# Twelve modulation loads moved from SyncE's queue to GpSimd's queue

**Trace summary.** How to read it: one execution, slowest core, us unless ns; L and a number is a source line. 1 busy time by engine, 2 the same in 40 slices (tenths; PEclk the granted TensorE clock), 3 DMA queues, 4 the chain that set the end, 5 groups by cost and what they waited for, 6 DMA issues and landing times.

```text
span 1824.7 us, 22554 instructions
## 1 busy us (share of the span) xinstructions
PE 1727.2 (95%) x9080; PEld 1435.1 (79%) x9080; DVE 986.7 (54%) x1248; ACT 686.7 (38%) x1010; POOL 340.5 (19%) x227
## 2 busy tenths in 40 slices
PE   8899999988988999889999999999999999999998
PEld 2688788888988956567888888887888788888886
DVE  2644439777687566757544444346446744444232
ACT  2443523333322276733433333232223244343321
POOL 3047303443143054512000000110002100000000
PEclk9899899999999867999999999999999899999999
DMA  8326440110111023032223322321322122332221
GB/s 335 114 79 193 110 150 24 47 47 24 47 47 47 1 92 115 24 93 88 74 92 102 105 89 84 107 90 48 109 98 93 46 93 92 97 109 88 87 85 65
DMA packets 153918, 161.14 MB, mean 88 GB/s; under 512 B 11383, under 2 KB 151144, under 8 KB 152680
## 3 DMA queue, kind: packets, MB, share of 16 engines
q1 hardware_dynamic: 153344, 159.74, 27.1%
q10 hardware_dynamic: 488, 0.18, 0.0%
HBM read 157.81 MB, written 2.10 MB: 88 GB/s over the span
## 4 chain that ended last, share of the span: by engine, by line
PE 83%; DVE 9%; ACT 3%; issue 2%; POOL 2%; DMA 0%; SPq 0%; DVEq 0%; ACTq 0%; POOLq 0%
PE ps L483 17%; PE ps L485 17%; PE ps L484 17%; PE ps L724 4%; PE ps L745 3%; PE ps L750 3%; ACT mod_raw_c L1131 1%; PE ps L834 1%; PE ps L538 1%; PE ps L851 1%; PE ps L873 1%; PE ps L808 1%; PE ps L852 1%; PE ps L853 1%; DVE w_lo L1423 1%
## 5 line engine op out<-in xcount | busy, mean ns | idle before, releaser
L1423 DVE TENSOR_TENSOR w_lo<-w_raw,w_hi 128x2048 fp32r<-128x2048 f32 x100 | 234.1, 2342 | 485.3 <-ACT w_hi L1077 485.3
L483 PE MATMUL ps<-h_hi,w_hi 128*128 128x512 f32 x968 | 380.2, 393 | 2.1 <-DVE w_lo L1423 2.1
L484 PE MATMUL ps<-h_lo,w_hi 128*128 128x512 f32 x968 | 379.3, 392 | 0.0
L485 PE MATMUL ps<-h_hi,w_lo 128*128 128x512 f32 x968 | 378.7, 391 | 0.0
L1077 ACT ACTIVATE w_hi<-w_raw 128x2048 fp32r<-128x2048 f32 x100 | 191.2, 1913 | 309.7 <-PE ps L485 272.3
L483 PEld LDWEIGHTS ps<-h_hi,w_hi 128*128 128x128 f32 x968 | 183.2, 189 | 40.5 <-DVE w_lo L1423 2.6
L485 PEld LDWEIGHTS ps<-h_hi,w_lo 128*128 128x128 f32 x968 | 183.3, 189 | 38.8
L484 PEld LDWEIGHTS ps<-h_lo,w_hi 128*128 128x128 f32 x968 | 183.3, 189 | 37.7
L1956 POOL TENSOR_TENSOR mod_raw_c<-mod_raw_c 128x1024 f32<-128x1024 f32 (+2 forms) x84 | 132.4, 1576 | 170.8 <-ACT mod_raw_c L1131 166.2
L2013 POOL TENSOR_TENSOR sum_acc_y<-sum_acc_y,sum_y 128x512 f32<-128x512 f32 x18 | 27.0, 1501 | 592.6 <-ACT sum_y L1307 592.6
L483 PE MATMUL ps<-mid_hi,w_hi 128*128 128x512 f32 x338 | 132.9, 393 | 0.0
(11 more groups left out here) (337 smaller groups left out, 2920.5 us busy)
## 6 DMA issues: line engine op xcount, KB each, us to landing
w_raw<-in_ffn_w_up SPq DMA_DIRECT2D x44, 1024.0 KB, 5.1
mod_raw_c<-in_mod_w SPq DMA_DIRECT2D x28, 1024.0 KB, 5.3
w_raw<-in_ffn_w_down SPq DMA_DIRECT2D x16, 896.0 KB, 4.7
mod_raw_e<-in_mod_w SPq DMA_DIRECT2D x12, 1024.0 KB, 5.3
w_raw<-in_sc_w_in SPq DMA_DIRECT2D x12, 1024.0 KB, 5.2
w_raw<-in_hyb_w_in SPq DMA_DIRECT2D x9, 1024.0 KB, 7.9
mod_raw_a<-in_mod_w SPq DMA_DIRECT2D x8, 1024.0 KB, 16.0
w_raw<-in_ffn_w_down SPq DMA_DIRECT2D x8, 1024.0 KB, 5.0
```

The source lines that it names most:

```text
L483: mm(dst, hi, xh[:, k0 + k, :], start=first and k == 0, stop=False)
L484: mm(dst, hi, xl[:, k0 + k, :], start=False, stop=False)
L485: i = mm(dst, lo, xh[:, k0 + k, :], start=False, stop=last and k == nk - 1)
L1423: V.tensor_tensor(wlo[s][:, :], raw[s][:, :], f32(whi[s][:, :]), ALU.subtract).then_inc(sem("w_lo"), 1)
```

**Timings so far.**

| | before |
|---|---|
| median of three runs | 1811.05 us (1810.21 to 1824.25) |
| profiled execution, time | 1826.54 us |
| profiled execution, span | 1824.7 us |
| PE busy | 1727.2 us (95%) |
| DVE busy | 986.7 us (54%) |
| ACT busy | 686.7 us (38%) |
| POOL (GpSimd) busy | 340.5 us (19%) |
| q1, SyncE's queue | 159.74 MB |

**Reference program.**

```python
mod = jnp.split(silu(c) @ mod_w[layer] + mod_b[layer], 6, axis=-1)
h = modulate(rms_norm(x, norm_mix_pre[layer]), mod[0], mod[1])
p = h @ w_in          # hybrid input projection
...
x = x + mod[2] * rms_norm(y, norm_mix_post[layer])
```

**Change tried.** The twelve loads leave SyncE's program. GpSimd issues the first two when `h` is complete, the event on which SyncE waited for them before, and each further one right behind the additions of the pair that held the slot. The consumers, the slots and the semaphores stay as they were.

```diff
-            def load_early(j):
-
-                if j == 0:
-                    sp.wait_ge(sem("h"), 2 * KC)
-                elif j >= 2:
-                    sp.wait_ge(sem("mod_acc"), acc_c(j - 2))
-                sp.dma_start(mraw_e[j % 2][:, :, :], mod_source(j)).then_inc(sem(f"mod_e{j % 2}"), 16)
...
-                for j in early_at(u - 2):
-                    load_early(j)
...
-            for u in range(U_WOUT - 2, U_WOUT + 2):
-                for j in early_at(u):
-                    load_early(j)
...
             pool.wait_ge(sem("h"), KC)
+            def load_early(j):
+
+                if j >= 2:
+                    pool.wait_ge(sem("mod_acc"), acc_c(j - 2))
+                pool.dma_start(mraw_e[j % 2][:, :, :], mod_source(j)).then_inc(sem(f"mod_e{j % 2}"), 16)
+
+            pool.wait_ge(sem("h"), 2 * KC)
+            load_early(0)
+            load_early(1)
             for j in range(EARLY):
                 mod_parts(j)
+                if j + 2 < EARLY:
+                    load_early(j + 2)
```

More of the change, by code:

```diff
@@ L212, in u_count, with mod_source @@
             return (s * (LEVELS - 1) + l) * 2 + d + 1
+        def mod_source(j):
+            layer, part = divmod(8 + j, MODS // 2)
+            return A["mod_w"][layer].rearrange("(k p) n -> p k n", p=P)[:, :, part * UW:(part + 1) * UW]
         def mod_block(i, lag):
@@ L352, in _ @@
             sp.dma_start(vrow[V_CCTX:V_CCTX + KC, 0, :], A["c_ctx"].rearrange("(c p) -> c p", p=P)).then_inc(sem("c_in"), 16)
-            def mod_source(j):
-                layer, part = divmod(8 + j, MODS // 2)
-                return A["mod_w"][layer].rearrange("(k p) n -> p k n", p=P)[:, :, part * UW:(part + 1) * UW]
-            def load_early(j):
-                if j == 0:
-                    sp.wait_ge(sem("h"), 2 * KC)
-                elif j >= 2:
-                    sp.wait_ge(sem("mod_acc"), acc_c(j - 2))
-                sp.dma_start(mraw_e[j % 2][:, :, :], mod_source(j)).then_inc(sem(f"mod_e{j % 2}"), 16)
             def load_mod_pair(j):
```

**After the run.** Run time went up by 0.8%.

The changed kernel took 1829.08 us (median of 13 runs, 1821.01 to 1839.20) against 1814.03 us before in the same comparison: a ratio of 1.008, 95% interval 1.0052 to 1.0109, about 15 us slower. The two profiled executions hide this: their spans are 1824.7 us before and 1825.9 us after, because the one of before was granted a lower mean TensorE clock over its span, 0.958 against 0.963 of full speed (between 600 and 800 us, far behind the change, 0.81 against 0.87), and runs of one kernel differ by over 10 us with that share.

What follows compares the result with a forecast made beforehand. TensorE was taken to bound the stretch, with 6.2 us of waits from SyncE's held queue; some 3 us back at best against 3 to 8 us of GpSimd issues gave about 2 us slower, 1813 us, range 1804 to 1832.

Steps and rivals of the forecast that it cites:

- the sum: Weight splits and GpSimd issues: some 3 us back at best against 3 to 8 us of issues, about 0 to 5 us slower.
- an issue of 5 us on GpSimd: Danger on GpSimd: some 10 us more for each two pairs, pairs lagging by over 20 us, about 1833 us.
- its 6.2 us of waits: TensorE between 95 and 260 us: 4.5 us for ScalarE's squares and 1.7 us for a low split.
- SyncE's held queue: SyncE's second pair load waits for GpSimd to free the slot; two issues span 6.83 us before a weight load leaves.
- The predicted gain of some 3 us at best: TensorE's waits: about 2 us of the 4.5 come back, and the 1.7 mostly.
- its loads leave at the same moments as before: Pair loads: addition, load, product, addition keep their timing, but each load costs GpSimd an issue in line with its additions.
- an issue costs 1 to 2 us: GpSimd, an assumption: three or four issues in line before the late pairs cost 3 to 8 us.
- the low split of unit 8 would start about 2 us earlier: VectorE: the low split moves only from 181.53 to about 179.6, behind its odd pair's product, which ends at 179.57.
- lagging pairs would hold ScalarE and VectorE: With issues of 5 us, pairs lag over 20 us at the last units; products in program order hold TensorE: about 1833 us.

**Why the prediction was right on the band and too small in the size.**

In this part a weight unit is 1 MB of projection weights and a pair 1 MB of modulation weights. The ring is the round of one of the two pair slots (load, product on ScalarE for even and on VectorE for odd pairs, three additions on GpSimd, next load); the high split is ScalarE's work on a weight unit, the low split VectorE's behind it; the stretch is the time from the high split of weight unit 3 to that of unit 11, in the hybrid projection.

Forecast were 1813 us, slightly slower, with a range of 1804 to 1832; measured were 1829.08 us, 15 us slower where the sum said 0 to 5. The range and "within 1%" held, the middle did not. That the range held is in part luck: its upper end stood for an issue of 5 us on GpSimd, and an issue took 1.2.

- **That TensorE bounds the stretch and that its 6.2 us of waits lead back to SyncE's held queue: the rows were read rightly, but nothing of the waits was there to be won.** With all loads on SyncE, weights released early and the even pair's load ahead of them, the ratio was 0.998 (0.994 to 1.002) and TensorE still waited 5.7 and 1.5 us. Behind the held queue stood the ring: in that run the low split of unit 8 followed a product that had itself waited 9.1 us for its pair. The predicted gain of some 3 us at best did not appear in the time of any run.
- **That the ring of the pairs stays and "its loads leave at the same moments as before": this step failed.** The sum priced the issue and put at nothing what the weight loads, once free, do to the ring. Over five rounds of the even slot, from GpSimd's start on pair 0 to that on pair 10, the ring took 96.1 us instead of 82.3. Of these 13.8 us, 8.1 are longer additions, 4.3 the longer time from a load's issue to its use, and 1.3 the wait ahead of the issue.
- **That an issue costs 1 to 2 us: the size was right.** The trace has 0.30 us of waiting and 0.90 us of issue. But it was booked as the main cost, and it is not: with all loads on SyncE, in the new order and with no DMA issued by GpSimd, the stretch took 138.2 us, against 138.4 after the change and 123.9 before.
- **That the low split of unit 8 would start about 2 us earlier: missed.** It started at 187.82 instead of 181.53 us, in a trace that was 3.3 us earlier when unit 3 was split (93.98 against 97.23).
- **That lagging pairs would hold ScalarE and VectorE, which take the products in program order, and so TensorE: this danger is what came,** though for another reason than a dear issue. TensorE's two waits grew from 6.2 to 17.5 us, and its mean granted clock in the three 20 us from 160 to 220 fell from 0.91, 0.83 and 0.91 to 0.83, 0.75 and 0.84.

The main cause is the order that the change gave up, weight loads behind the even pair's load. In the new order, with SyncE issuing everything, the stretch took 138.2 us, as after the change (138.4); with the weights as early but the even load ahead of them it took 127.5, against 123.9 before. Before the change, SyncE's one queue sent both pair loads ahead of a weight load, and the weight loads took 7.9 us while the pairs took 5.3 (medians). Once SyncE is not held, the weight load leaves as soon as its buffer is free, ahead of the even pair's load (152.39 and 153.25 us in one round, 171.60 and 173.87 in the next). Two things follow:

- The even load shares the DMA engines with it and comes late: 8.75 us from issue to use instead of 5.26 in the worst round, 6.1 to 7.5 in the other three in which ScalarE waited for it. With the weight loads cut to an eighth, the loads landed in 5.8 us (median) and the ring lost 9.0 instead of 13.8 us, all but 0.1 of it in the additions.
- The even additions start late enough, and VectorE's low split early enough, that product and split both fall on them. Two of the three additions then run long, 8.2 to 8.4 us in all instead of 5.9 to 6.5, in four of the five rounds; the odd additions get the time back (4.6 instead of 6.5 us), but the odd pair does not set the ring. When the low split was made to wait for the even additions, these took 26.9 instead of 38.0 us in the five rounds, and the stretch fell from 138.4 to 127.1 us; the time of the whole kernel, 1.0047 of before (1.0019 to 1.0074), does not tell this run from the change.

The "SBUF — State Buffer" page of the Trainium skill, section "Who interferes with whom", says that a VectorE instruction with two inputs in SBUF contends with a GpSimd instruction that reads SBUF. The traces agree: product and low split both have two such inputs. In the eight traces of this case the third additions of the twelve pairs, 96 in all, took 2.59 to 2.75 us where they started while one of the two ran (25 times) and 0.72 to 0.74 us otherwise (71 times).

The issuer has a price of its own beside this. With GpSimd issuing and SyncE held as before, the stretch still took 133.5 us: the odd load was used 7 to 10 us after its issue, with a weight load from the other queue 0.2 us ahead of it. The "DMA: Bandwidth & Descriptors" page of the Trainium skill, section "SWDGE vs HWDGE vs iDMA", has the two kinds of queues feed different queues inside each DMA engine, which takes turns between them. That run agrees: between 138 and 195 us weights landed in 6.2 us instead of 7.9, pairs in 8.0 instead of 5.3 (medians). So the place ahead on SyncE's queue worked like a priority. That it is lost because the two loads have different issuers is the likeliest reading, and not shown, as the weight load was also 0.2 us ahead; it fits that in the run with the delayed low split one even load left 2.0 us ahead of a weight load on the other queue and still took 8.1 us, while another with the same lead took 5.7. How the 14.5 us divide between order and issuer can't be stated as a sum, since either alone brings most of it (14.3 and 9.6 us).

**What to carry to other kernels.**

A queue that is blocked can be doing useful work: it may keep a transfer that has slack behind one that closes a ring. Before unblocking it, ask which of the two transfers is on the ring, and keep that one ahead, on the same queue. And when a load comes earlier, look at what its consumers will now run on top of: an engine's operation can slow another's without any semaphore between them.

**What was not expected of the hardware.**

- GpSimd's additions lengthen by a step under VectorE: the 128x256 addition took 0.73 us or 2.6 us, and nothing between. From pair 4 on, an even and the next odd pair's additions sum to 12.8 to 13.1 us both before (mostly 6.5 and 6.5) and after (mostly 8.4 and 4.6); which of the two pairs loses the time is what changed.
- GpSimd's queue is a software queue with packets of 3.9 KB on average (12.58 MB in 3264 packets), where SyncE's has 1.0 KB (147.16 MB in 140864). Undisturbed it landed 1 MB in 5.8 us from the start of the issue, against 5.2 to 5.3 on SyncE's.
